# A decoder step on one core: head 0's experts chosen ahead of the sample's normalisation, head 1's among the first dot products

## The chip, the core and the metric

One Trainium2 chip, of which this kernel uses one core. The core has five engines that run their own instruction streams and meet only at semaphores: TensorE (PE; its weight loads are listed as PEld), VectorE (DVE), ScalarE (ACT), GpSimd (POOL) and SyncE (SP). Sixteen DMA engines move data between HBM and the on-chip memory SBUF; TensorE writes its sums to eight PSUM banks. The metric is the device time of one execution in microseconds (us), as a median over runs.

## What is computed

One inference step of a one-layer decoder, for 256 prompt rows (two tiles of 128) and 8 sample rows, all in float32: modulated normalisation, an input projection, attention and a matrix memory side by side, an output projection, then a mixture of experts. The change lies between the output projection and the mixture. Cut to that, the reference is:

```python
x  = layer_norm(ALPHA * x + g1 * (mixed @ w_out), ln1_g, ln1_b)
h2 = standardize(x) * (1.0 + sc2) + sh2
# peer_rows, for each row of h2, 8 heads
qry  = (h @ w_query).reshape(R, 8, 2, 128)
half = einsum('rpsd,snd->rpsn', qry, sub_keys)          # 2 x 128 scores a head
half_s, half_i = top_k(half, 16)                        # 16 best of each half
cand_s = half_s[:, :, 0, :, None] + half_s[:, :, 1, None, :]
best_s, best_j = top_k(cand_s.reshape(R, 8, 256), 16)   # 16 experts a row and head
idx = take_along_axis(cand_i, best_j)                   # of 16384 experts
act = gelu(einsum('rd,rpkd->rpk', h, expert_u[idx]))
f   = einsum('rpk,rpkd->rd', softmax(best_s) * act, expert_v[idx])
x   = layer_norm(ALPHA * x + g2 * f, ln2_g, ln2_b)
```

## The kernel before

The program is one stream per engine, written out by hand, in the order in which each engine executes it; `q.wait_ge(sems(name), n)` and `E.wait(name)` hold a stream until a semaphore has come so far. No planner reorders anything. The stage before the change is the sample's attention: SP fetches pages of cached values (L460, groups of four, each waiting for a free slot) and TensorE adds them up in `values()`, between pieces of the output projection `y_rows(t, j)` of prompt tile t and output half j. Then comes the part at issue.

VectorE runs `norm2(t)` for tile 0, tile 1 and the sample (t = 2). Each takes the projection's sums, and normalises twice; each of the two normalisations sends a variance to GpSimd, which returns its reciprocal root by a power (`rsqrt(t)`, L527), and the second writes `H2` and counts up `h2_ready`. TensorE transposes `H2` (`h2_T`), ScalarE copies that back, and TensorE multiplies it by the query weights in chunks of 128 columns, two chunks to a head (`queries(c, ...)`): first chunks 0 to 3 for tile 0 alone, which serve heads 0 and 1, and after the sample's `h2_T(2)` the loop L1090 over chunks 0 to 7 for the rest of the rows. `scores(n)` multiplies by the keys. The unit n is a head of tile 0 (0 to 7), of tile 1 (8 to 15), or all heads of the sample (16).

VectorE's `topk(n, part)` chooses unit n's 16 experts in 11 parts; part 10 gives the indices (`idx_ready`) and a spread copy of them (`vidx_arg`), which TensorE's `pick_rows(n)` puts in another order; `rows_picked(n)` stores that for the V rows (`vidx_ready`). Before the change `topk(0)` and `topk(1)` run one after the other after `norm2(2)` (L2017), then come `dots(n)` and `weights_of(n)` for every unit. `dots(n)` multiplies each gathered row of `expert_u` by `H2`, one per expert, and from unit 1 on has one part of the next unit's `topk` after each of the first 11.

GpSimd issues all gathers, in one fixed order, one indirect DMA of 128 rows of 4 KB (512 KB) for each expert of a unit, 264 for U and 256 for V by the page. The ring in SBUF holds 8 gathers of U and 8 of V (`UR = 8`). A U slot is free when its dot product is done (`u_slot_free`). V slots lie where query weights were: the first four count as free when chunks 0 to 3 of L1090 are done, the next four after chunks 4 to 7 (`v_slot_free`, L1098); from then on a V slot is freed by TensorE's weighted sum `add_rows(n, k)`, which needs the weights of unit n. Ahead of its gathers GpSimd runs all six `rsqrt` (L572).

Of the kernel before, what the change touches and what calls it, by code (L numbers as in the profile page):

```python
# [235 lines left out]
def build(nc, A, O):  # L236
    ctx = ExitStack()
    with ctx:
# [107 lines left out]
        vidx_bank, wT_bank = bank[1][:, 256:256 + PK], bank[1][:, 384:512]  # L346
# [44 lines left out]
        WQ_LATE = MOD[:, DM:5 * DM]  # L391
# [30 lines left out]
        def _(q):  # L422
# [43 lines left out]
            for c in range(16):  # L466
# [48 lines left out]
        def _(q):  # L515
# [56 lines left out]
            for t in range(3):  # L572
                rsqrt(t)
                rsqrt(t)
# [38 lines left out]
            q.wait_ge(sems("h2_ready"), 3)  # L613
# [27 lines left out]
        def _(q):  # L641
# [341 lines left out]
            def y_rows(t, j, between=None):  # L983

                for k in range(KT):
# [19 lines left out]
            def values_between(j):  # L1005

                def between(k):
                    if (j, k) in ((0, 5), (1, 4)):
                        values()
                return between  # L1010
# [15 lines left out]
            E.op(m, "gate_mm")  # L1026

            E.wait("smem_ready")
            mix_T(2, 4)
# [7 lines left out]
            def h2_T(t):  # L1037

                rows = P if t < 2 else NB
                E.wait("h2_ready")  # L1040
                for k in range(KT):
                    m = tr(bank[4 + k // 4][:, (k % 4) * rows:(k % 4 + 1) * rows], H2[0:rows, t, k * P:(k + 1) * P])
                E.op(m, "tail_mm")

            def scores(n):

                if n >= 2:
                    q.wait_ge(sems("scores_used"), n)
                    q.wait_ge(sems("q_out"), 2 * (min(n, PH - 1) + 3))
                for e in range(2):  # L1050
# [3 lines left out]
            def pick_rows(n):  # L1054

                q.wait_ge(sems("vidx_arg"), n + 1)
                q.wait_ge(sems("scores_used"), 2)
                if n:
                    q.wait_ge(sems("vidx_ready"), n)
                E.op(mm(vidx_bank, XI[n % 2], cst[:, C_GRP:C_GRP + PK]), "vidx_mm")  # L1060
# [9 lines left out]
            h2_T(0)  # L1070
            q.wait_ge(sems("sk_in"), 16)
            for e in range(2):
                m = tr(bank[2][:, e * P:(e + 1) * P], SKN[:, e * P:(e + 1) * P])
            E.op(m, "tail_mm")
            E.wait("h2T_out")
# [5 lines left out]
            E.wait("h2T_out")  # L1081
            q.wait_ge(sems("q_out"), 2)
            scores(0)
            q.wait_ge(sems("q_out"), 4)
            h2_T(1)
            scores(1)
            E.wait("h2T_out")
            h2_T(2)
            E.wait("h2T_out")
            for c in range(8):  # L1090
# [8 lines left out]
                if c == 3:  # L1099
                    pick_rows(0)  # L1100
# [87 lines left out]
        def _(q):  # L1188
# [178 lines left out]

            for t in range(3):
                r0, rows = t * P, (P if t < 2 else NB)
                b0 = 0  # L1370
                if t == 2:
# [6 lines left out]
                    store(O["m_sample"].rearrange("o b h -> (o b) h"), sM[0:NB, :])  # L1378
                E.wait("tail_mm")
# [7 lines left out]
            def h2T_out(t):  # L1387

                r0, rows = t * P, (P if t < 2 else NB)
                E.wait("tail_mm")  # L1390
                for e in range(2):
                    m = a.activation(HTv[:, 4 * e:4 * e + 4, r0:r0 + rows],
                                     bank[4 + e][:, 0:4 * rows].rearrange("p (k r) -> p k r", k=4), ACT.Copy)
                    if e == 0:
                        E.op(m)
                E.op(m, "h2T_out")

# [24 lines left out]
            h2T_out(0)  # L1422
            E.wait("tail_mm")
            E.op(a.activation(SKT, bank[2][:, 0:256], ACT.Copy), "h2T_out")
# [4 lines left out]
            h2_to_bank(0)  # L1429
            h2T_out(2)  # L1430
            best(0)
# [63 lines left out]
        def _(q):  # L1495
# [298 lines left out]
            q.wait_ge(sems("ln1_in"), 80)  # L1794
            E.wait("mixT_out", 2)

            def norm2(t):
# [4 lines left out]
                vec = lambda n, col: GV[sl, n * DM:(n + 1) * DM] if t < 2 else MOD[sl, col:col + DM]  # L1802
                x, y, h2 = Xv[sl, t, :], MIXv[sl, t, :], H2[sl, t, :]
                g1 = vec(0, 2 * DM)
# [249 lines left out]
```

## Time and profile before

| | us |
|---|---|
| median of 3 runs | 1114.95 |
| lowest and highest run | 1114.89, 1120.95 |
| the profiled execution, its own time | 1116.84 |
| its span, first to last instruction | 1115.1 |
| busy in it: TensorE / VectorE / GpSimd / ScalarE | 859.0 / 751.8 / 627.0 / 101.2 |

The rows further down come from the one profiled execution; its times count from the span's start. The page shows the span in 40 slices of 27.9 us, with a digit for the busy share in tenths. A timeline row is an instruction or a run of equal ones (x16): start, duration, engine, source line, operation, what it writes and reads, and in brackets the idle time before it and what ended that. A float32 matrix product shows as two instructions. PEclk is the granted TensorE clock: 1.00 is 2.4 GHz, 0.50 is 1.2 GHz.

### The profile page before, as it was taken

What the parts mean: (1) busy time and instruction counts of PE and PEld (TensorE: products, weight loads), DVE (VectorE), ACT (ScalarE), POOL (GpSimd) and SP (SyncE); (2) the same over time, 40 slices, a digit from 0 to 9 for tenths busy, and PEclk for the clock granted to TensorE, in tenths of its full rate; (3) what the DMA queues carried; (4) which work ended last, traced back from release to release, by engine and by line L of the source; (5) the groups of instructions that cost most, each with busy time, mean ns of one, the idle gap of its engine ahead of it and who ended that gap; (6) DMA issues with size and microseconds to landing.
All of it is one profiled execution on the core that took longest, in us unless ns stands there. A gap on an engine that the chain in (4) does not pass through costs nothing.

```text
span 1115.1 us, 10117 instructions
## 1 busy us (share of the span) xinstructions
PE 859.0 (77%) x3007; PEld 314.3 (28%) x3007; DVE 751.8 (67%) x1708; ACT 101.2 (9%) x320; POOL 627.0 (56%) x608
## 2 busy tenths in 40 slices
PE   2799994677798773988888777777777777777776
PEld 0475643243522373332232111111111111111111
DVE  2367889544575598876665866777786767776754
ACT  0111111471100120000000000000000000000000
POOL 0045556940000027677677677777677777777672
PEclk8899996798789997899999899999999999999999
DMA  9979999689999459999999999999999999999995
GB/s 325 388 248 372 386 393 383 251 337 333 340 320 385 170 192 399 408 410 407 408 409 410 409 410 409 409 410 410 409 410 410 410 408 410 406 406 409 407 401 209
DMA packets 141612, 413.21 MB, mean 371 GB/s; under 512 B 14891, under 2 KB 21968, under 8 KB 138452
## 3 DMA queue, kind: packets, MB, share of 16 engines
q0 software_dynamic: 76608, 278.97, 63.1%
q1 hardware_dynamic: 49828, 110.13, 27.2%
q10 hardware_dynamic: 15122, 23.47, 6.0%
q8 instruction: 24, 0.39, 0.1%
q14 instruction: 30, 0.25, 0.1%
HBM read 406.18 MB, written 6.37 MB: 370 GB/s over the span
## 4 chain that ended last, share of the span: by engine, by line
DMA 37%; POOL 20%; PE 13%; DVE 11%; issue 10%; SPq 6%; ACT 2%; ACTq 0%; POOLq 0%; DVEq 0%; PEldq 0%
POOL ring L583 17%; DMA ring<-in_expert_v,vidx 17%; DMA ring<-in_expert_u,idx 11%; PE bank L645 6%; DMA ring<-in_cache_k 6%; PE bank L648 6%; SPq L460 4%; DMA ring<-in_w_ada 3%; SPq L455 2%; DVE ring L1906 2%; DVE ra L1565 1%; PE bank L656 1%; DMA ring<-in_cache_v 1%; POOL ht L549 1%; POOL mod L547 1%
## 5 line engine op out<-in xcount | busy, mean ns | idle before, releaser
L648 PE MATMUL bank<-ring,mix 128*32 128x512 f32 (+1 forms) x1088 | 462.2, 603 | 127.5 <-DMA ring<-in_expert_v,vidx 119.0
L1906 DVE CUSTOM_DVE_ANT_0 ring<-ring,bank 128x1024 f32<-128x1024 f32 x256 | 311.4, 1219 | 169.3 <-DMA ring<-in_expert_u,idx 167.4
L583 POOL DMA_INDIRECT ring<-in_expert_u,idx x264 | 249.9, 947 | 106.2 <-issue 67.1
L583 POOL DMA_INDIRECT ring<-in_expert_v,vidx x256 | 243.4, 951 | 83.8 <-issue 58.7
L648 PEld LDWEIGHTS bank<-ring,mix 128*32 128x32 f32 (+1 forms) x1088 | 88.8, 110 | 465.2 <-DMA ring<-in_expert_v,vidx 287.8
L539 POOL TENSOR_TENSOR ra<-ra 128x1024 f32<-128x1024 f32 x32 | 75.0, 2346 | 88.8 <-DVE ra L1565 88.8
L527 POOL TENSOR_TENSOR small<-small 128x1 f32<-128x1 f32 (+1 forms) x9 | 6.0, 670 | 169.0 <-DVE small L1816 142.7
L1565 DVE TENSOR_TENSOR ra<-ring,bank 128x2048 f32<-128x2048 f32 x32 | 73.1, 2287 | 36.1 <-PE bank L645 19.7
L645 PE MATMUL bank<-ht,ring 128*128 128x264 f32 (+2 forms) x448 | 93.2, 371 | 4.6 <-DVE w L1555 2.6
L645 PE MATMUL bank<-ring,ht 128*128 128x512 f32 (+1 forms) x240 | 85.3, 636 | 2.5 <-ACT ht L1381 1.5
L645 PEld LDWEIGHTS bank<-ht,ring 128*128 128x128 f32 x448 | 79.1, 201 | 18.4 <-issue 4.8
L645 PEld LDWEIGHTS bank<-ring,ht 128*128 128x128 f32 (+1 forms) x240 | 32.5, 168 | 51.4 <-issue 49.8
L645 PE MATMUL bank<-ring,small 128*9 128x512 f32 x192 | 30.6, 758 | 16.3 <-DMA ring<-in_w_ada 15.9
L648 PE MATMUL bank<-ring,lt 128*8 128x512 f32 x256 | 34.0, 634 | 11.7 <-DMA ring<-in_cache_v 11.3
L1577 DVE TENSOR_REDUCE w<-ra 128x32 f32<-128x1024 f32 x32 | 38.9, 1214 | 2.6 <-POOL ra L539 1.5
L656 PE MATMUL bank<-cst,mix 128*128 128x128 f32 (+1 forms) x40 | 10.1, 349 | 35.3 <-DVE mix L1940 31.8
L645 PE MATMUL bank<-ht,mod 128*128 128x264 f32 x128 | 30.6, 392 | 0.0
L1448 ACT ACTIVATE small<-small 128x16 f32<-128x16 f32 (+1 forms) x17 | 3.7, 215 | 274.9 <-DVE small L1921 274.9
L645 PEld LDWEIGHTS bank<-ht,mod 128*128 128x128 f32 x128 | 23.7, 190 | 10.7 <-issue 7.0
L1906 DVE DVE_READ_ACCUMULATOR2_ANT small<- 128x1 f32 x264 | 21.8, 83 | 0.0
L1408 ACT ACTIVATE small<-small 128x16 f32<-128x16 f32 x17 | 5.3, 309 | 172.3 <-DVE small L1863 172.3
L656 PEld LDWEIGHTS bank<-cst,mix 128*128 128x128 f32 (+1 forms) x40 | 6.2, 175 | 51.5 <-DVE mix L1940 45.4
(334 smaller groups left out, 737.8 us busy)
## 6 DMA issues: line engine op xcount, KB each, us to landing
ring<-in_cache_k SPq DMA_DIRECT2D x128, 256.0 KB, 8.1
ring<-in_cache_v SPq DMA_DIRECT2D x128, 256.0 KB, 5.2
ring<-in_w_ada SPq DMA_DIRECT2D x10, 2048.0 KB, 10.6
ring<-in_w_in ACTq DMA_DIRECT2D x5, 2048.0 KB, 14.8
ring<-in_expert_u,idx POOLq DMA_INDIRECT x264, 13.2
ring<-in_w_in SPq DMA_DIRECT2D x2, 2048.0 KB, 20.5
ring<-in_w_ada ACTq DMA_DIRECT2D x2, 2048.0 KB, 10.9
ring<-in_w_out SPq DMA_DIRECT2D x2, 2048.0 KB, 12.3
```

Source lines behind the costliest of these rows:

```text
L455: pages = [q.value_load(ptab[0:1, e:e + 1]) for e in entries]
L460: q.dma_start(ring_t[:, 8192 + at:8192 + at + N], rows[bass.ds(page, 1), :, :].rearrange("g r n -> (g r) n")).then_inc(sems(f"kv{x % 4}"), 16)
L539: E.op(g.tensor_tensor(part[:, :, 0:AD // 2], part[:, :, 0:AD // 2], part[:, :, AD // 2:], ALU.add), "kp_folded")
L547: step(g.tensor_tensor(TAP[:, :, 0:SEQ - sh], QKT[:, 8:16, 0:SEQ - sh], cwv[:, :, j:j + 1].broadcast_to([P, 8, SEQ - sh]), ALU.mult))
L549: step(g.tensor_tensor(QK[:, :, sh:SEQ], QK[:, :, sh:SEQ], TAP[:, :, 0:SEQ - sh], ALU.add))
L583: nc.gpsimd.indirect_dma_start(ring_t[:, to:to + DM], None, table, bass.IndirectOffsetOnAxis(index[:, at:at + 1], 0)).then_inc(sems(f"{rin ...
L645: return nc.tensor.matmul(out, lhsT, rhs, start=start, stop=stop)
L648: return nc.tensor.matmul(out, lhsT, rhs, start=False, stop=False, skip_group_check=True)
L656: return nc.tensor.transpose(out, in_, cst[0:rows, C_EYE:C_EYE + rows])
L1565: E.op(v.tensor_tensor(KP[x % 2].rearrange("p (g n) -> p g n", g=4), pages, bank[4 + b % 2][:].unsqueeze(1).broadcast_to([P, 4, AW]), ALU. ...
L1577: E.op(v.tensor_reduce(LK[b % 2][:, x % 4 * 32:(x % 4 + 1) * 32], KP[x % 2].rearrange("p (x d) -> p x d", d=AD)[:, :, 0:AD // 2], AX, ALU. ...
L1906: E.op(v.tensor_tensor_reduce(out=u, in0=u, in1=h2, scale=1.0, scalar=0.0, op0=ALU.mult, op1=ALU.add, accum_out=w[:, k:k + 1]), "u_slot_free")
```

## The change

VectorE: `topk(0)` and `rows_picked(0)` move between `norm2(1)` and `norm2(2)`; `topk(1)` leaves the stretch ahead of the loop, and its parts come after the first 11 products of `dots(0)`, as they do for later units. TensorE: tile 0's `h2_T(0)` moves ahead, into the last half of tile 1's projection (to banks 0 and 2), of which the second half now comes after the small transposes and the gate product; the keys are transposed there too; `scores(0)` comes right after query chunk 1; `pick_rows(0)` comes before the sample's `h2_T(2)`, from bank 0. ScalarE: the copies follow that order. GpSimd: the gathers wait for two tiles of `H2` instead of three; the first 8 U gathers are issued ahead of the sample's two `rsqrt`; then U and V gathers alternate. SP: the ln1 vectors and two of the sample's vectors are loaded one group of V pages earlier, the late query weights and two ln2 vectors once tile 1 is normalised, to other places in SBUF.

```diff
@@ sync
-                elif c == 13:
+                elif c == 12:
                     q.wait_ge(sems("state_T_out"), 1)
                     load(RA[:, 2 * DM:3 * DM], A["ln1_g"].partition_broadcast(P), "ln1_in")
                     load(RA[:, 3 * DM:4 * DM], A["ln1_b"].partition_broadcast(P), "ln1_in")
+                    load(SGATE, mods[0:NB, 2 * DM:3 * DM], "ln1_in")
+                    load(SSCALE, mods[0:NB, 4 * DM:5 * DM], "ln1_in")
...
-            q.wait_ge(sems("var_ready"), 6)
-            load(MOD[0:NB, 2 * DM:3 * DM], mods[0:NB, 2 * DM:3 * DM], "ln1_in")
             q.wait_ge(sems("h2_ready"), 2)
-            load(MOD[0:NB, 3 * DM:5 * DM], mods[0:NB, 3 * DM:5 * DM], "ln1_in")
+            load(SSHIFT, mods[0:NB, 3 * DM:4 * DM], "ln1_in")
+            q.wait_ge(sems("cs_stored"), 32)
+            load(WQ_LATE.rearrange("p (k n) -> p k n", k=KT), w_q[:, :, 2 * N:3 * N], "wq_in")
+            load(RA[:, 0:DM], A["ln2_g"].partition_broadcast(P), "ln2_in")
+            load(RA[:, DM:2 * DM], A["ln2_b"].partition_broadcast(P), "ln2_in")
...
             q.wait_ge(sems("h2_ready"), 3)
-            q.wait_ge(sems("cs_stored"), 32)
-            load(WQ_LATE.rearrange("p (k n) -> p k n", k=KT), w_q[:, :, 2 * N:3 * N], "wq_in")
-            load(RA[:, 0:DM], A["ln2_g"].partition_broadcast(P), "ln2_in")
-            load(RA[:, DM:2 * DM], A["ln2_b"].partition_broadcast(P), "ln2_in")
@@ gpsimd
-            for t in range(3):
+            for t in range(2):
                 rsqrt(t)
                 rsqrt(t)
...
-            q.wait_ge(sems("h2_ready"), 3)
+            q.wait_ge(sems("h2_ready"), 2)
             E.op(g.memset(MIX[:, 0:2 * WPITCH], 0.0), "pool_zero")
             q.wait_ge(sems("blocks_used"), BO + 1)
             q.wait_ge(sems("idx_ready"), 1)
-            for k in range(PK):
+            for k in range(UR):
                 gather_u(0, k)
-                if k == UR - 1:
-                    for j in range(UR // 2):
-                        gather_v(0, j)
+            rsqrt(2)
+            rsqrt(2)
+            for k in range(UR, PK):
+                gather_u(0, k)
+                if k > UR:
+                    gather_v(0, k - UR - 1)
+            gather_v(0, UR - 1)
             for n in range(LAST - 1):
                 q.wait_ge(sems("idx_ready"), n + 2)
                 for k in range(PK):
                     gather_u(n + 1, k)
-                    if n or k >= UR // 2:
+                    if n or k >= UR:
                         gather_v(n, k)
@@ tensor
-            for j in range(2):
-                m = y_rows(1, j, values_between(j))
-            E.op(m, "y_mm")
+            y_rows(1, 0, values_between)
+            y_rows(1, 1, None, range(0, 4))
+            values()
+            h2_T(0)
             E.wait("smem_ready")
...
             E.op(m, "gate_mm")
+            E.op(y_rows(1, 1, None, range(4, KT)), "y_mm")
+            q.wait_ge(sems("sk_in"), 16)
+            for e in range(2):
+                m = tr(bank[4][:, e * P:(e + 1) * P], SKN[:, e * P:(e + 1) * P])
+            E.op(m, "tail_mm")
 
             E.wait("smem_ready")
+            E.wait("h2T_out", 2)
             mix_T(2, 4)
...
             for c in range(4):
                 if c >= 2:
                     q.wait_ge(sems("q_out"), c - 1)
                 queries(c, bank[4 + c % 2], slice(0, P))
-            E.wait("h2T_out")
-            q.wait_ge(sems("q_out"), 2)
-            scores(0)
+                if c == 1:
+                    q.wait_ge(sems("q_out"), 2)
+                    scores(0)
             q.wait_ge(sems("q_out"), 4)
             h2_T(1)
             scores(1)
+            pick_rows(0)
             E.wait("h2T_out")
             h2_T(2)
...
-                if c == 3:
-                    pick_rows(0)
@@ vector
-                    if 0 < n < LAST and k < TOPK_PARTS:
+                    if n < LAST and k < TOPK_PARTS:
                         topk(n + 1, k)
...
             norm2(1)
+            for part in range(TOPK_PARTS):
+                topk(0, part)
+            rows_picked(0)
             E.wait("y_mm")
-            q.wait_ge(sems("ln1_in"), 112)
+            q.wait_ge(sems("ln1_in"), 128)
             norm2(2)
             E.op(v.memset(ZEROS, 0.0), "setup_seen")
-            for n in range(2):
-                for part in range(TOPK_PARTS):
-                    topk(n, part)
-            rows_picked(0)
```

## Rows read from the trace of the kernel before

**Rows 1.** The page, 40 slices: busy tenths of the DMA engines, GB/s.

```profile
DMA  9979999689999459999999999999999999999995
GB/s 325 388 248 372 386 393 383 251 337 333 340 320 385 170 192 399 408 410 407 408 409 410 409 410 409 409 410 410 409 410 410 410 408 410 406 406 409 407 401 209
```

**Rows 2.** Windows, 10 us: length, busy us (instructions) by engine, clock, DMA share, GB/s.

```profile
390.00:400.00 10.00, 6.67 (x59) 6.36 (x57) 9.62 (x15) 3.04 (x7) 1.08 (x2) 1.00 0.02 5
```

**Rows 3.** Timeline of GpSimd.

```profile
353.21 1.66 POOL L527 TENSOR_TENSOR small<-small 128x1 f32<-128x1 f32 x1 [101.48 <-DVE small L1816]
...
410.86 1.06 POOL L583 DMA_INDIRECT ring<-in_expert_u,idx  x1 [8.92 <-DVE idx L1877]
...
420.94 0.93 POOL L583 DMA_INDIRECT ring<-in_expert_v,vidx  x1 [0.30 <-issue]
...
454.25 0.94 POOL L583 DMA_INDIRECT ring<-in_expert_v,vidx  x1 [2.59 <-PE bank L648]
...
1103.83 0.56 POOL L637 TENSOR_TENSOR small<-small 128x1 f32<-128x1 f32 x1 [8.58 <-DVE small L1969]
```

**Rows 4.** Timeline of VectorE.

```profile
375.42 1.29 DVE L1806 TENSOR_TENSOR mix<-bank,mod 128x512 f32<-128x512 f32 x2
...
389.66 1.28 DVE L1806 TENSOR_TENSOR mix<-bank,mod 8x512 f32<-8x512 f32 x2 [2.86 <-DMA mod<-mods]
...
395.26 1.27 DVE L1819 SCALAR_TENSOR_TENSOR x<-mix,small,ra 8x1024 f32<-8x1024 f32 x1
...
399.62 1.27 DVE L1819 SCALAR_TENSOR_TENSOR r<-mix,small,mod 8x1024 f32<-8x1024 f32 x1
...
401.47 0.42 DVE L1841 MAX8 small<-bank 128x8 f32<-128x128 f32 x2
...
409.80 0.18 DVE L1877 SCALAR_TENSOR_TENSOR idx<-small 128x16 uint32<-128x16 f32 x1
...
419.32 1.21 DVE L1906 CUSTOM_DVE_ANT_0 ring<-ring,bank 128x1024 f32<-128x1024 f32 x1
...
441.82 1.22 DVE L1906 CUSTOM_DVE_ANT_0 ring<-ring,bank 128x1024 f32<-128x1024 f32 x1
...
445.46 0.29 DVE L1940 TENSOR_TENSOR mix<-cst,small 128x128 f32<-128x128 f32 x1
```

**Rows 5.** Timeline of SP's DMA issues.

```profile
387.17 0.29 SPq L424 DMA_DIRECT2D sn<-mods  x1
...
400.92 0.40 SPq L424 DMA_DIRECT2D mod<-in_w_query  x1
```

**Rows 6.** Timeline of TensorE.

```profile
366.40 3.70 PE L645 MATMUL bank<-ring,ht 128*128 128x512 f32 x8
...
370.47 1.88 PE L645 MATMUL bank<-r,cst 128*8 128x512 f32 x4
...
375.38 0.66 PE L656 MATMUL bank<-cst,mix 8*128 8x8 f32 x8 [3.03 <-DVEq L2009]
...
385.08 1.09 PE L656 MATMUL bank<-cst,r 128*128 128x128 f32 x8
...
387.35 7.41 PE L645 MATMUL bank<-ht,ring 128*128 128x128 f32 x64 [0.95 <-ACT ht L1392]
...
402.04 9.11 PE L645 MATMUL bank<-ht,ring 128*128 128x136 f32 x64 [0.38 <-ACT ht L1392]
...
412.88 14.49 PE L645 MATMUL bank<-ht,ring 128*128 128x264 f32 x64
```

**Rows 7.** U gathers issued from 410 to 414, issue to landing.

```profile
DMA to landing us min/median/max: 4.4/5.2/5.9
```

**Rows 8.** Windows, 2 us, TensorE: length, busy us (instructions), clock, DMA share, GB/s.

```profile
310.00:312.00 2.00, 2.00 (x12) 0.50 1.06 413
...
402.00:404.00 2.00, 1.96 (x8) 0.50 0.88 240
...
454.00:456.00 2.00, 2.00 (x5) 0.50 1.02 408
```

More of the change, by code:

```diff
@@ L345, in build @@
         S_BANK = lambda n: 1 if n == 1 else 0
-        vidx_bank, wT_bank = bank[1][:, 256:256 + PK], bank[1][:, 384:512]
+        vidx_in = lambda n: bank[1 if n else 0][:, 256:256 + PK]
+        wT_bank = bank[1][:, 384:512]
         XQ, G2Q, LGQ, LBQ, YQ = (SN[:, 1024 + 256 * i:1280 + 256 * i] for i in range(5))
@@ L390, in build @@
         SLOT = [0, 1, 2, 3] + [n % 2 for n in range(4, BQ)] + [3, 2]
-        WQ_LATE = MOD[:, DM:5 * DM]
+        WQ_LATE = MOD[:, 0:4 * DM]
+        SGATE, SSCALE, SSHIFT = RA[0:NB, 5 * DM:6 * DM], MOD[0:NB, 5 * DM:6 * DM], MOD[0:NB, 4 * DM:5 * DM]
         ADA = [(0, n) for n in range(4)] + [(1 + n // 4, BA + n) for n in range(8)]
@@ L981, in _, with y_rows @@
             values()
-            def y_rows(t, j, between=None):
-                for k in range(KT):
+            def y_rows(t, j, between=None, ks=range(KT)):
+                for k in ks:
                     if between is not None:
@@ L1004, in _, with h2_T, values_between @@
             E.op(m, "y_mm")
[L1005 to L1010, printed above, removed]
+            def h2_T(t):
+                rows, b0, step = (P, 0, 2) if t == 0 else (P if t < 2 else NB, 4, 1)
+                E.wait("h2_ready")
+                for k in range(KT):
+                    m = tr(bank[b0 + step * (k // 4)][:, (k % 4) * rows:(k % 4 + 1) * rows], H2[0:rows, t, k * P:(k + 1) * P])
+                E.op(m, "tail_mm")
+            def values_between(k):
+                if k == 5:
+                    values()
             values()
             E.wait("kq_used", 2)
-            for j in range(2):
-                m = y_rows(1, j, values_between(j))
-            E.op(m, "y_mm")
+            y_rows(1, 0, values_between)
+            y_rows(1, 1, None, range(0, 4))
+            values()
+            h2_T(0)
             E.wait("smem_ready")
@@ L1036, in _ @@
                 E.op(mm(bank[6 + j][0:NB, :], cst[:, C_SEL:C_SEL + NB], YP[j]), "y_mm")
[L1037 to L1043, printed above, removed]
             def scores(n):
@@ L1049, in scores @@
                     q.wait_ge(sems("q_out"), 2 * (min(n, PH - 1) + 3))
+                if n == 2:
+                    q.wait_ge(sems("vidx_ready"), 1)
                 for e in range(2):
@@ L1068, in queries @@
                 E.op(m, "tail_mm")
[L1070 to L1074, printed above, removed]
-            E.wait("h2T_out")
             block_in(BQ)
@@ L1366, in _, with h2T_out @@
             store(O["m_prompt"].rearrange("o b h -> (o b) h"), mprev[0:1, :])
+            def h2T_out(t):
+                r0, rows = t * P, (P if t < 2 else NB)
+                b0, step = (4, 1) if t else (0, 2)
+                E.wait("tail_mm")
+                for e in range(2):
+                    m = a.activation(HTv[:, 4 * e:4 * e + 4, r0:r0 + rows],
+                                     bank[b0 + step * e][:, 0:4 * rows].rearrange("p (k r) -> p k r", k=4), ACT.Copy)
+                    if e == 0:
+                        E.op(m)
+                E.op(m, "h2T_out")
             for t in range(3):
@@ L1378, in _ @@
                     store(O["m_sample"].rearrange("o b h -> (o b) h"), sM[0:NB, :])
+                    h2T_out(0)
+                    E.wait("tail_mm")
+                    E.op(a.activation(SKT, bank[4][:, 0:256], ACT.Copy), "h2T_out")
                 E.wait("tail_mm")
@@ L1386, in _ @@
                 E.op(a.activation(YP[j], bank[6 + j][:], ACT.Copy), "mixT_out")
[L1387 to L1396, printed above, removed]
             def h2_to_bank(t):
@@ L1429, in _ @@
             h2_to_bank(0)
+            best(0)
             h2T_out(2)
-            best(0)
             for c in range(8):
@@ L1792, in _ @@
             q.sem_inc(sems("smem_ready"), 1)
-            q.wait_ge(sems("ln1_in"), 80)
+            q.wait_ge(sems("ln1_in"), 112)
             E.wait("mixT_out", 2)
@@ L1801, in norm2 @@
                 sl = slice(0, rows)
-                vec = lambda n, col: GV[sl, n * DM:(n + 1) * DM] if t < 2 else MOD[sl, col:col + DM]
+                vec = lambda n, row: GV[sl, n * DM:(n + 1) * DM] if t < 2 else row
                 x, y, h2 = Xv[sl, t, :], MIXv[sl, t, :], H2[sl, t, :]
-                g1 = vec(0, 2 * DM)
+                g1 = vec(0, SGATE)
                 for e in range(2):
@@ L1893, in rows_picked @@
                 q.wait_ge(sems("vidx_mm"), n + 1)
[L1894 removed]
+                E.op(v.tensor_copy(vtok[:, n * PK:(n + 1) * PK], vidx_in(n)), "vidx_ready")
             def dots(n):
```

12 lines of the change are left out of this document (4 added, 8 removed).

## The prediction

> **What bounds the kernel now.** I read the slices of the page first: from about 420 us to the tail the DMA engines stay at nine tenths and near 410 GB/s, slice after slice [rows 1]. That stretch fetches the experts' rows, 264 gathers of U and 256 of V, and it is limited by what it moves. So the end lies where it lies because of when that stream starts and how often it runs dry: a microsecond won or lost before 460 us should come out at the end. Next I read the windows. Between 390 and 400 us the DMA engines move 5 GB/s [rows 2]: everything waits for the first list of indices. That is the hole the change goes for.
>
> Then the chain of waits and the timelines of GpSimd, VectorE and TensorE, for what sets the first gather and the next holds. VectorE normalises tile 1 (from 375.42), then the sample (389.66 to 400.89), then chooses heads 0 and 1 (from 401.47); head 0's indices are there at 409.98 and the first gather goes out at 410.86 [rows 3, 4]. Gathers leave about every 1.26 us: eight lie between 410.86 and 420.94 [rows 3]. The first one that waits again is the 34th, V row 8 of head 0, at 454.25: it needs TensorE's first sums, which need head 0's weights, ready at 445.75 after its last dot product of 441.82 [rows 3, 4].
>
> **The change, part by part, in the profiled execution's own time.**
>
> *Loads.* SP issues two more loads of eight rows ahead of the last V pages, some 0.3 us each [rows 5]; SP's issues are on the chain there, so the last V products come up to 0.6 us later (0 if the pages wait for free slots; I take 0.6). ln1's two loads pass two groups of pages, so tile 0's normalisation starts earlier; VectorE then waits for the V products all the same, so that gives nothing. The late query weights and two ln2 rows move from 400.92 [rows 5] to about 386, into the empty stretch [rows 2]: hidden, and the DMA engines are clear before the gathers. The twelve quarter loads follow them; their reader is the end of the kernel.
>
> *TensorE ahead of the queries.* After the last V products (366.4, now 367.0) come tile 0's transposes (1.1), the small ones (0.4), the gate product (1.9), and only then the second half of tile 1's products (3.7) [rows 6]. So tile 1's sums are there at 367.0 + 1.1 + 0.4 + 1.9 + 3.7 = 374.1, and VectorE starts on them 1.3 us earlier. The sample's transposes wait for the keys' copy (about 0.4 + 0.5): 375.0 against 375.38 [rows 6]. The sample's block is thus 0.4 us earlier and ends at 384.7 where 385.08 stands [rows 6]. Two of the four query chunks (half of 7.4) and 0.9 for copy and scores put head 0's scores at 384.7 + 3.7 + 0.9 = 389.3. (The 0.9 and the 0.4 + 0.5 before it are estimates from the short copies around them.) VectorE is free at 374.1 + 11.2 = 385.3, by the sample's duration, so the scores are last.
>
> *Head 0 first.* The choice takes 8.5 us to the indices [rows 4]: 397.8, first gather 398.7, which is 12.2 us earlier. If nothing else moved, that would be the gain. Three holds follow.
>
> *First hold: GpSimd's queue.* The sample's normalisation starts after the choice and the pick, at 399.0. It needs a reciprocal root 5.6 us in (389.66 to 395.26 [rows 4]), at 404.6. But GpSimd has eight gathers ahead of it, 10.1 us, to 408.8; the power takes 0.56 [rows 3]; VectorE goes on at 409.5, 4.9 us late. The sample is done at 399.0 + 11.2 + 4.9 = 415.1 instead of 400.89. The power after gathers has a row only in the tail (0.56); the first one after long other work took 1.66 [rows 3]. I take 0.56, its nearest row; upper end 1.1 more.
>
> *Second hold: the ring.* There are eight U slots. The ninth U gather needs the first dot product done: 415.1 + 0.6 + 1.2 = 416.9. From 408.8 until then no gather goes out. The tenth U gather goes, and behind it stands V row 0, whose slot TensorE frees after the first four query chunks of tile 1 and the sample. These follow the sample's transposes: 1.2 us after it is done (402.04 against 400.89), then 9.1 [rows 4, 6]: 425.4. V row 4 needs the other four chunks, 14.5 [rows 6]: 439.9. Between lie eight gathers, 10.1 us, so GpSimd is blocked again from 435.7 to 440.1. In the kernel before, both slots were free before GpSimd came to them. This is the price I see as decisive: V gathers are put between U gathers, and the U rows behind them wait as well.
>
> *Third hold: head 0's weights.* U row 15 is the third gather after V row 4: 440.1 + 3.8 = 443.9. Gathers that start on idle DMA engines land after 4.4 to 5.9 us [rows 7]: 449.8, so the last dot product is 8.0 us later than 441.82. The second head's choice inside these dot products costs nothing more: 8.9 us (half of 401.47 to 419.32 [rows 4]) leave the stretch before the loop and enter one that waits for rows. The weights follow at the same 3.9, the 34th gather 8.5 after that: 462.2 against 454.25, 8.0 later. TensorE runs at 0.50 there now [rows 8], and is idle before it in both kernels. At 1.0 that step could be up to half shorter, 4.2; but the 33rd gather goes out at 440.1 + 14 x 1.26 = 457.7, so at most 3.2 us can come back.
>
> *Credit.* At that point 33 gathers are out in both kernels. Now the 33rd is 3.5 us old, then 4.5: the engines have 1.0 us less left to do.
>
> **Sum:** 8.0 - 1.0 = +7.0 us: 1116.84 + 7.0 = 1123.8 for the profiled execution, which stands 1.9 above the median of 1114.95; the median would be 1122. Bounds of this case: down 3.2 (clock) and 0.6 (SP), up 1.1 (power) and up to 2 of clock: 1118 to 1125.
>
> **Two rules weighed.** The Trainium skill, "DMA: Bandwidth & Descriptors", section "Rules for kernel authors", says to issue transfers early and wait for them late, since the fixed cost then overlaps. By it the change would gain its 12.2 us; no run here shows that yet, and the rows on slots speak for the holds. The Trainium skill, "GPSIMD Engine Reference", section "Instruction dispatch", puts about 6 us on the first call of a freshly loaded routine. By it the change between gathers and power, twice, would give an estimate of +12 us; the trace disagrees for a power after gathers, with 0.56 [rows 3].
>
> **Rivals.** (a) *Slow clock in the query chunks*, the one on the slower side. TensorE stands nearly idle from about 394 to 415, then has 128 products in a row, and the V slots hang on them. At 1.2 GHz eight of these take 1.96 us [rows 8], 0.245 each; at full clock 64 products of 128 columns took 7.41, 0.116 each [rows 6]. In the same chunks now, 9.1 us for 64, the clock was low at the start and the 0.142 each shows that it soon rose: about 3 us at the low level. A stretch around 311, after an idle one, was still low [rows 8], and so was the one at 455, nine us after work began. If the low clock lasts eight to ten us longer than now, the chunks lose 1 - 0.116 / 0.245, a little over half, of that: 5 us, 1127. It decides from 4 us of loss, at 1126. Against it: these dense 128-column chunks recovered quickly before. (b) *The V wait does not bind*, because slots come free sooner than I read. Then VectorE sets the pace: dot products from 415.7, 16 x 1.2 plus 8.9, end at 444, about as now; only the drained queue is gained, some 2 us: 1113. Even so the early start is not kept, which limits any gain. (c) *The early start is kept whole*: 1114.95 - 12.2 = 1103. It needs the first weights 12 us earlier, at 433, against the rows on VectorE. (d) *GpSimd pays for changing routine*, from gathers to the power and back: at the 1.1 of the rows, twice, 1124. By the second rule above, twice 6, it would be an estimated 1134. (e) *The choice is not early*, since the query weights land late: they were in use at 387.35 without a wait on a transfer [rows 6], so hardly.
>
> **How the numbers follow.** Own case 0.72; (a) 0.13; (b) 0.07; (c) 0.03; (d) with a large price 0.03; (e) 0.02, near 1134. Within 1% (11 us, about what a measurement here can tell) are my case and (b), less a share of mine whose terms add up badly: 0.78. Slower by over 1%, beyond 1126: (a), (d), (e) in good part: 0.18. Faster, below 1104: (c): 0.04. The range runs from (b) to (a): 1113 to 1128.
>
> **What will show it.** First gather near 399. A first power right behind the eighth gather, with VectorE waiting some 5 us for it. No gather between about 409 and 417, again before 425, and before 440. Low DMA slices between 400 and 445. Head 0's weights near 454 and the 34th gather near 462. I am wrong if V row 0 goes out before 420, if head 0's weights come before 446, or if the stream no longer runs near 410 GB/s afterwards.

## The result, and the profile after

The changed kernel is **slower**: 1129.24 us, the median of 4 runs (1124.31 to 1132.35), against 1117.36 for the kernel before; ratio 1.0111 [1.0082, 1.0139], so 9 to 16 us, about 12.4. A second comparison, below, gave 1.0097 [1.0067, 1.0128]. The forecast was 1122, or +7.0, with a range to 1128: the sign of the sum was right, its size was a little over half of what came. The 1117.36 is the median of the three runs of the table above and a fourth (1119.77); the forecast stood on 1114.95, so 2.4 us of the distance between 1122 and 1129.24 are in the kernel before.

The profiled execution took 1131.29 us with a span of 1129.5, against 1116.84 and 1115.1. The page first. The line answers to [rows 1]: 40 slices (now 28.2 us), GB/s moved.

```profile
GB/s 326 386 242 380 387 393 378 258 337 324 349 295 359 212 229 222 345 412 409 405 410 409 409 410 408 410 409 410 410 410 410 409 409 410 409 409 409 409 410 207
```

The hole is filled a little (212 and 229 where 170 and 192 stood), but behind it 222 and 345 stand where 399 and 408 did: the stream starts earlier and then starves: from 402 to 452 us it moves 223 GB/s on average. From the eighteenth slice on it runs near 410 as before.

The timeline of GpSimd shows the starving. Lines left out are gathers that follow each other with 0.30 or 0.31 between them.

```profile
402.40 1.06 POOL L585 DMA_INDIRECT ring<-in_expert_u,idx  x1 [12.42 <-DVE idx L1885]
...
411.89 0.93 POOL L585 DMA_INDIRECT ring<-in_expert_u,idx  x1 [0.31 <-issue]
412.85 0.56 POOL L529 TENSOR_TENSOR small<-small 8x1 f32<-8x1 f32 x1
416.59 0.55 POOL L529 TENSOR_TENSOR small<-small 8x1 f32<-8x1 f32 x1 [3.18 <-DVE small L1824]
421.16 0.99 POOL L585 DMA_INDIRECT ring<-in_expert_u,idx  x1 [4.03 <-DVE small L1914]
422.69 0.94 POOL L585 DMA_INDIRECT ring<-in_expert_u,idx  x1 [0.53 <-DVE small L1914]
431.41 0.94 POOL L585 DMA_INDIRECT ring<-in_expert_v,vidx  x1 [7.79 <-PEq L1107]
...
446.38 0.94 POOL L585 DMA_INDIRECT ring<-in_expert_v,vidx  x1 [5.34 <-PEq L1107]
...
450.10 0.94 POOL L585 DMA_INDIRECT ring<-in_expert_u,idx  x1 [0.30 <-issue]
...
469.07 0.93 POOL L585 DMA_INDIRECT ring<-in_expert_v,vidx  x1 [4.37 <-PE bank L654]
```

The first gather goes out at 402.40, 8.5 us before the 410.86 of [rows 3]. Behind the eighth stand the two powers of the sample, then the ninth gather, which waits 4.03 us for the first dot product. Then V row 0 waits 7.79 and V row 4 waits 5.34 for TensorE's query chunks (L1107), with U rows queued behind both. U row 15 goes out at 450.10, and the 34th gather at 469.07 where 454.25 stood: 14.8 later.

VectorE, answering to [rows 4]: the first power holds the sample's normalisation up by 5.24 us; the last two dot products of head 0 wait 5.82 and 1.88 for their rows; then come the weights.

```profile
413.52 1.27 DVE L1827 SCALAR_TENSOR_TENSOR x<-mix,small,ra 8x1024 f32<-8x1024 f32 x1 [5.24 <-POOL small L529]
...
417.87 1.27 DVE L1827 SCALAR_TENSOR_TENSOR r<-mix,small,mod 8x1024 f32<-8x1024 f32 x1
...
453.42 1.22 DVE L1914 CUSTOM_DVE_ANT_0 ring<-ring,bank 128x1024 f32<-128x1024 f32 x1 [5.82 <-DMA ring<-in_expert_u,idx]
...
456.53 1.22 DVE L1914 CUSTOM_DVE_ANT_0 ring<-ring,bank 128x1024 f32<-128x1024 f32 x1 [1.88 <-DMA ring<-in_expert_u,idx]
...
460.28 0.29 DVE L1948 TENSOR_TENSOR mix<-cst,small 128x128 f32<-128x128 f32 x1
```

TensorE, answering to [rows 6], with the last V products first:

```profile
368.69 1.90 PE L654 MATMUL bank<-ring,lt 128*8 128x512 f32 x16
...
392.10 0.71 PE L651 MATMUL bank<-lt,r 128*128 128x128 f32 x4 [0.37 <-ACT r L1435]
...
419.29 0.99 PE L662 MATMUL bank<-cst,r 8*128 8x8 f32 x8 [16.70 <-DVE r L1827]
420.66 10.23 PE L651 MATMUL bank<-ht,ring 128*128 128x136 f32 x64 [0.38 <-ACT ht L1381]
431.35 14.48 PE L651 MATMUL bank<-ht,ring 128*128 128x264 f32 x64 [0.45 <-ACT r L1431]
```

TensorE waits 16.70 us for the sample's rows, and the chunks that free the V slots start at 420.66 instead of 402.04. The windows of 2 us of the same stretch (length, busy us of PE, PEld, DVE, ACT, POOL, granted clock, DMA share, GB/s) show that the clock was at 1.2 GHz until about 426, and that the DMA engines stood empty before V row 0 and again before V row 4:

```profile
422.00:424.00 2.00, 2.00 (x11) 2.00 (x11) 2.00 (x7) 0.00 (x0) 1.09 (x2) 0.50 0.59 125
424.00:426.00 2.00, 2.00 (x11) 2.00 (x11) 2.00 (x9) 0.41 (x3) 0.00 (x0) 0.52 0.78 254
426.00:428.00 2.00, 2.00 (x20) 2.00 (x19) 2.00 (x8) 0.41 (x3) 0.00 (x0) 1.00 0.46 178
428.00:430.00 2.00, 2.00 (x19) 2.00 (x19) 2.00 (x8) 0.41 (x3) 0.00 (x0) 1.00 0.03 8
430.00:432.00 2.00, 1.55 (x11) 1.31 (x10) 2.00 (x8) 0.41 (x3) 0.59 (x1) 1.00 0.00 0
...
446.00:448.00 2.00, 0.81 (x6) 0.74 (x6) 1.23 (x2) 0.66 (x5) 1.32 (x2) 1.00 0.00 0
```

**One measure for all traces.** Three numbers add up to a span: the end of the last V products (368.69 + 1.90 = 370.59 here), the way from there to the 34th gather, and the rest. In the kernel before, the V products end at 366.47:

```profile
364.57 1.90 PE L648 MATMUL bank<-ring,lt 128*8 128x512 f32 x16
```

| trace | V products end | 34th gather after it | rest of the span | ratio of the times |
|---|---|---|---|---|
| before | 366.47 | 87.8 | 660.9 | 1 |
| before, again | 367.60 | 86.9 | 661.6 | one run |
| changed | 370.59 | 98.5 | 660.4 | 1.0111 [1.0082, 1.0139] |
| changed, again | 370.12 | 98.3 | 661.1 | 1.0097 [1.0067, 1.0128] |
| head 0's U rows first | 369.07 | 86.2 | 660.8 | 1.0001 [0.9981, 1.0021] |
| sample's roots on ScalarE | 373.07 | 94.3 | 661.2 | 1.0057 [1.0038, 1.0077] |
| both of these | 367.98 | 82.6 | 660.8 | 0.9959 [0.9939, 0.998] |
| choice after the sample again | 371.00 | 87.1 | 660.8 | 1.0008 [0.9991, 1.0024] |
| both, loads as before | 367.57 | 81.9 | 660.9 | 0.9942 [0.992, 0.9964] |
| 48 idle products | 367.77 | 98.2 | 661.2 | 1.0097 [1.0067, 1.0127] |
| 58 idle products | 368.88 | 95.6 | 660.7 | 1.0087 [1.0065, 1.0109] |

The rest is 660.4 to 661.6 in all eleven: **the end follows the 34th gather at a nearly fixed distance**, whatever happened before it. In the two traces of before and changed, 14.4 us of span are 4.1 ahead of the V products' end, 10.7 on the way, and -0.4 behind. The first column moves by up to 5.3 us (367.77 to 373.07) among the eight kernels with early loads, which are the same up to there; the second is where the change shows, 10.5 to 11.6 us.

### The profile page after: what moved, and what is told of

Its sections match the earlier page's. It is cut to its first block, busy times and chain, and to the rows that moved or that the text cites. A ratio compares the mean times of both kernels' runs of the same rounds, so it can differ in the third digit from the quotient of the medians.

```text
span 1129.5 us, 10116 instructions
## 1 busy us (share of the span) xinstructions
PE 862.1 (76%) x3007; PEld 319.7 (28%) x3007; DVE 752.1 (67%) x1708; ACT 101.2 (9%) x320; POOL 628.6 (56%) x608
## 4 chain that ended last, share of the span: by engine, by line
DMA 37%; POOL 20%; PE 15%; DVE 9%; issue 9%; SPq 7%; ACT 2%; ACTq 0%; POOLq 0%; DVEq 0%; PEldq 0%
POOL ring L585 16%; DMA ring<-in_expert_u,idx 15%; DMA ring<-in_expert_v,vidx 12%; PE bank L651 8%; DMA ring<-in_cache_k 6%; PE bank L654 5%; SPq L462 4%; DVE ring L1914 3%; DMA ring<-in_w_ada 3%; SPq L457 2%; DVE ra L1573 1%; PE bank L662 1%; DMA ring<-in_cache_v 1%; POOL ht L551 1%; POOL mod L549 1%
## 5 line engine op out<-in xcount | busy, mean ns | idle before, releaser
L585 POOL DMA_INDIRECT ring<-in_expert_v,vidx x256 | 242.8, 948 | 98.3 <-issue 57.5
L651 PE MATMUL bank<-ring,small 128*9 128x512 f32 x192 | 31.3, 773 | 16.2 <-DMA ring<-in_w_ada 15.8
L662 PE MATMUL bank<-cst,r 128*128 128x128 f32 (+3 forms) x72 | 10.2, 290 | 18.7 <-DVE r L1827 16.7
## 6 DMA issues: line engine op xcount, KB each, us to landing
ring<-in_w_ada ACTq DMA_DIRECT2D x2, 2048.0 KB, 10.5
ring<-in_w_out SPq DMA_DIRECT2D x2, 2048.0 KB, 12.2
```

What stands on the lines that cost most here:

```text
L585: nc.gpsimd.indirect_dma_start(ring_t[:, to:to + DM], None, table, bass.IndirectOffsetOnAxis(index[:, at:at + 1], 0)).then_inc(sems(f"{rin ...
L651: return nc.tensor.matmul(out, lhsT, rhs, start=start, stop=stop)
L662: return nc.tensor.transpose(out, in_, cst[0:rows, C_EYE:C_EYE + rows])
```

## The experiments

All keep the whole computation; the last two add products whose results nobody reads (the "idle products" of the table).

**The changed kernel again**, beside the next three on one chip.

> The changed kernel unaltered, for a second trace beside the other edits. Theory A (the holds of the gather stream make the whole loss): counted from the end of the last V products, the 34th gather goes out some 98.5 us later (469.07 against 370.59 in the first trace; 454.25 against 366.47, 87.8, in the kernel before), whatever the transfers ahead of it did; ratio to the kernel before 1.009 to 1.014. Rival B (a part of the loss lies ahead of the change, in the V pages, since the first trace was 3.5 us late there already): the last V products end 3 to 4 us later than in the kernel before again, near 370.5.

Measured 1128.33 us, 1.0097 [1.0067, 1.0128], with 98.3 us from V products to 34th gather. The loss came again, most of it in the same stretch, as theory A had it. But the V products end at 370.12, where rival B put them; what that is worth is taken up with the loads, below.

**Head 0's U rows first.** The rows 8 to 15 no longer stand behind V gathers; V rows 4 to 7 go out with the next head's U rows.

```diff
             for k in range(UR, PK):
                 gather_u(0, k)
-                if k > UR:
-                    gather_v(0, k - UR - 1)
-            gather_v(0, UR - 1)
+            for k in range(UR // 2):
+                gather_v(0, k)
...
-                    if n or k >= UR:
+                    if n or k >= UR // 2:
                         gather_v(n, k)
```

> Only the order of head 0's gathers is changed: after the sample's two roots come U rows 8 to 15 without V rows between them, then V rows 0 to 3, and V rows 4 to 7 between the next head's U rows, as in the kernel before. Theory A1 (the V rows in between, whose slots hang on the sample's queries, make most of the loss): U row 15 goes out near 433 instead of 450, head 0's weights come about 11 us earlier, the 34th gather about 87 us after the last V products; 10 to 12 us faster than the changed kernel, ratio to the kernel before 0.997 to 1.002. Rival A2 (the roots behind eight gathers and the choice ahead of the normalisation make it): at most 3 us come back, ratio 1.008 or more.

Measured 1116.84 us, 1.0001 [0.9981, 1.0021], inside 0.997 to 1.002. The timeline of GpSimd from row 13 of U to V row 0, then V row 4 and the 34th gather:

```profile
428.45 0.94 POOL L585 DMA_INDIRECT ring<-in_expert_u,idx  x1 [0.62 <-DVE small L1913]
430.38 0.94 POOL L585 DMA_INDIRECT ring<-in_expert_u,idx  x1 [0.99 <-DVE small L1913]
431.90 0.94 POOL L585 DMA_INDIRECT ring<-in_expert_u,idx  x1 [0.59 <-DVE small L1913]
433.15 0.94 POOL L585 DMA_INDIRECT ring<-in_expert_v,vidx  x1 [0.30 <-issue]
...
444.59 0.94 POOL L585 DMA_INDIRECT ring<-in_expert_v,vidx  x1 [0.30 <-PEq L1106]
...
455.25 0.93 POOL L585 DMA_INDIRECT ring<-in_expert_v,vidx  x1 [0.96 <-PE bank L653]
```

U row 15 goes out at 431.90 instead of 450.10; both V gathers that waited now wait 0.30. TensorE's chunks are hardly faster (9.92 and 14.48, for 10.23 and 14.48); only what was queued behind them has moved. The way to the 34th gather falls from 98.4 (the mean of the two changed traces) to 86.2, by 12.2 us: V gathers that wait for slots ahead of U rows, in one in-order queue, were the larger part of the loss. (This edit takes away both the waits and the V gathers themselves; the choice put back, below, parts the two.) Without them the kernel is level with the kernel before; its way is 0.7 to 1.6 us shorter, which the times don't show.

**The sample's two roots on ScalarE**, as a logarithm and an exponential, so that no power stands behind gathers.

```diff
-            rsqrt(2)
-            rsqrt(2)
...
             best(0)
+            for made in (8, 9):
+                q.wait_ge(sems("var_ready"), made)
+                E.op(a.activation(rstd[0:NB, 2:3], mv[0:NB, 5:6], ACT.Ln))
+                E.sync()
+                E.op(a.activation(rstd[0:NB, 2:3], rstd[0:NB, 2:3], ACT.Exp, scale=-0.5), "rstd_ready")
             h2T_out(2)
```

> Only the sample's two reciprocal roots move from GpSimd, where they stand behind eight gathers, to ScalarE, as a logarithm and an exponential. Theory A1: VectorE's wait of 5.2 us goes, so the sample, its queries and both V holds come 5 us earlier, and the 34th gather too: 4 to 6 us faster than the changed kernel, ratio to the kernel before 1.005 to 1.008. Rival A2 (the roots are the main cost): 9 us or more come back, ratio below 1.003. Rival C (only the clock of the query chunks sets when V slots come free): the chunks still start cold and no more than 2 us come back.

Measured 1123.54 us, 1.0057 [1.0038, 1.0077]. On VectorE the wait of 5.24 us is one of 0.55:

```profile
411.23 1.27 DVE L1830 SCALAR_TENSOR_TENSOR x<-mix,small,ra 8x1024 f32<-8x1024 f32 x1 [0.55 <-ACT small L1441]
```

The way falls by 4.1 us, to 94.3, nearly all of the 4.7 that left VectorE, and the ratio lies in A1's range. V row 0 still waits, 8.25 us: the two holds are in series, and this takes one of them away.

**Both edits together.**

> Both edits, the order of head 0's gathers and the roots on ScalarE. If the two holds are separate and in series (theory A1), head 0's weights come some 5 us earlier than with the order alone, and the 34th gather 82 to 84 us after the last V products, 4 to 6 less than in the kernel before: ratio to the kernel before 0.993 to 0.997. If the dot products with the second head's choice between them set the pace in any case (rival D), it is no faster than the order alone: 0.997 to 1.002.

Measured 1112.82 us, 0.9959 [0.9939, 0.998]: faster than either kernel, so the rival D falls. The way is 82.6 us; 12.2 and 4.1 add up to 16.3, and 15.8 came. The page shows the stream full one slice earlier than in the changed kernel (339 and 406 where 222 and 345 stood):

```profile
GB/s 324 383 249 375 386 393 392 247 324 352 335 312 383 197 282 339 406 410 406 409 409 409 409 410 409 409 409 409 410 410 409 410 409 410 409 409 409 404 408 198
```

**The kernel before again**, one look beside the next two, for the spread of the first column.

> The kernel before unaltered, one look for a second trace. Theory A: whatever the V pages do, the 34th gather goes out 87.8 us after the end of the last V products, and the span ends 660.8 us after that gather (660.4 to 661.2 in the six traces so far). Rival B: if the V products again end near 366.5, where the changed kernel's traces have 368 to 373, the change also costs 2 to 4 us ahead of its own stretch; if they end between 368 and 371, the 366.5 was chance.

1117.94 us; the way is 86.9 where the first trace had 87.8, and the rest 661.6 where 660.8 was expected. The V products end at 367.60, 1.1 later, between the marks of the two readings (366.5, and 368 to 371), so this trace alone doesn't decide between them.

**The choice after the sample's normalisation again.** With it go back the sample's powers (ahead of all gathers), the pick (behind the first four chunks) and the order of two copies on ScalarE; all else of the change is kept. The cut shows VectorE's part.

```diff
-            for part in range(TOPK_PARTS):
-                topk(0, part)
-            rows_picked(0)
             E.wait("y_mm")
...
             norm2(2)
             E.op(v.memset(ZEROS, 0.0), "setup_seen")
+            for part in range(TOPK_PARTS):
+                topk(0, part)
+            rows_picked(0)
```

> Of the changed kernel only the order of the choice is undone: head 0's experts are chosen after the sample's normalisation again, with the sample's roots ahead of all gathers and the pick between query chunks; the early scores, the early transposes, the second head's choice among the dot products, the alternating gathers and the early loads stay. Theory A1 (V slots come too late because the sample is normalised after the choice): both V holds vanish though U and V rows still alternate, first gather about 39.5 us after the V products, the 34th about 85; ratio to the kernel before 0.996 to 1.000, 10 us or more faster than the changed kernel. Rival E (alternating U and V rows is bad in itself): the 34th gather stays above 92 us and the ratio above 1.004.

Measured 1119.31 us, 1.0008 [0.9991, 1.0024]; way 87.1 where 85 was expected, first gather 41.65 us after the V products where 39.5 was. No V gather waits here:

```profile
412.65 1.06 POOL L585 DMA_INDIRECT ring<-in_expert_u,idx  x1 [11.05 <-DVE idx L1884]
...
425.21 0.94 POOL L585 DMA_INDIRECT ring<-in_expert_v,vidx  x1 [0.31 <-issue]
...
435.14 1.32 POOL L585 DMA_INDIRECT ring<-in_expert_v,vidx  x1 [0.31 <-issue]
...
458.05 0.94 POOL L585 DMA_INDIRECT ring<-in_expert_v,vidx  x1 [4.21 <-PE bank L652]
```

So A1 holds in kind, with a ratio just above its 1.000, and E falls as the cause: the place of head 0's choice, with the powers that go with it, makes the loss, by putting the sample, and with it the chunks that free V slots, behind it. It came out 2 us later than A1 had it, and the trace shows where. The first gather is 2.8 us earlier than in the kernel before (41.65 us after the V products for 44.4), but U row 15 is not (68.25 for 68.1 and 68.3 in the two traces of before): six V gathers go out ahead of it instead of four, 1.24 us each. So the alternation has a small price of its own, about 2.5 us by this count, even where no slot is waited for. The pieces that stayed, the second head's choice among the dot products and the order of TensorE's pieces, come out level with before together; this kernel doesn't tell them apart.

**Both edits, and the loads where they were** (ln1's at the thirteenth group, the sample's two vectors behind the query weights).

```diff
-                elif c == 12:
+                elif c == 13:
...
-                    load(SGATE, mods[0:NB, 2 * DM:3 * DM], "ln1_in")
-                    load(SSCALE, mods[0:NB, 4 * DM:5 * DM], "ln1_in")
...
                 weights(BQ + j, w_q, j)
+            load(SGATE, mods[0:NB, 2 * DM:3 * DM], "ln1_in")
+            load(SSCALE, mods[0:NB, 4 * DM:5 * DM], "ln1_in")
...
-            q.wait_ge(sems("ln1_in"), 112)
+            q.wait_ge(sems("ln1_in"), 80)
```

> The version with both edits (order of head 0's gathers, roots on ScalarE), and ln1's loads back behind the page group where the kernel before has them, the sample's two vectors behind the query weights. Theory B1 (SP's two more issues ahead of the last V pages cost about 0.6 us): within 1 us of the version with both edits, ratio to the kernel before 0.993 to 0.997. Rival B2 (moving the ln1 loads ahead of two page groups costs 2 us or more): ratio 0.992 or less.

Measured 1112.19 us, 0.9942 [0.992, 0.9964], the lowest of all, and within 1 us of the version with early loads, as B1 had it. The two intervals overlap, so what the early loads cost isn't shown by the times. The traces bound it: from ScalarE's copy of the state (301.55 us in before, 305.09 in changed) to the V products' end it is 64.6 to 64.9 us in three traces with loads as before, and 63.1 to 68.5 in eight with early loads, 65.8 on average. About 1 us, then, with a wide spread. Counted from the span's start, the V products end 2.6 us later on average in the eight than in the three; 1.6 of this is there already at that copy, which stands ahead of every edit (301.55 to 302.95 in the three, 301.66 to 306.44 in the eight). So rival B of the first experiment is right by about 1 us; whether the 1.6 is more than chance isn't shown.

**Idle products against the slow clock**, 48 in one kernel and 58 in a second one, of 128 columns each, between the pick and the sample's transposes.

```diff
             E.wait("h2T_out")
+            for _ in range(48):
+                mm(bank[4][:, 0:P], cst[:, 0:P], cst[:, 0:P])
             h2_T(2)
```

> The changed kernel with 48 more products of 128 columns on TensorE (results unused) ahead of the sample's transposes, while it waits for the sample's rows, so that its query chunks find the clock at 2.4 GHz. Theory C1 (the slow start of the chunks is a small term): chunks 0 to 3 take 7 to 8 us instead of 10.2, the V slots come 2 to 3 us earlier and so does the 34th gather, 95.5 to 96.5 us after the V products; ratio to the kernel before 1.006 to 1.009. Rival C2 (the low clock is most of the loss that was not forecast, 4 us or more with the weights' step after it): 94.5 us or less, ratio below 1.005.

Measured 1127.12 us, 1.0097 [1.0067, 1.0127], way 98.2: nothing gained. But the test missed its aim. The products ended 3.0 us before the transposes, and the granted clock was down again for the chunks (TensorE's timeline, then windows):

```profile
399.61 13.76 PE L651 MATMUL bank<-cst 128*128 128x128 f32 x96
416.38 1.02 PE L662 MATMUL bank<-cst,r 8*128 8x8 f32 x8 [3.02 <-DVE r L1829]
417.78 9.99 PE L651 MATMUL bank<-ht,ring 128*128 128x136 f32 x64 [0.38 <-ACT ht L1383]
```

```profile
414.00:416.00 2.00, 0.00 (x0) 0.00 (x0) 1.96 (x2) 0.00 (x0) 0.32 (x1) 0.93 0.18 72
416.00:418.00 2.00, 1.24 (x9) 1.15 (x10) 1.84 (x5) 0.29 (x2) 0.00 (x0) 0.50 0.30 104
418.00:420.00 2.00, 2.00 (x10) 2.00 (x11) 2.00 (x10) 0.00 (x0) 1.12 (x2) 0.50 0.52 170
```

With 58 the gap is 0.9 us.

> As with 48 extra products, but 58, so that TensorE works up to within a microsecond of the sample's rows (with 48 it stood idle for 3.0 us ahead of them, the clock fell again and the chunks took 9.99 us). Theory C1: the clock stays at 2.4 GHz, chunks 0 to 3 take 7 to 8 us, the V slots and the 34th gather come 2 to 3 us earlier, 95.5 to 96.5 us after the V products; ratio to the kernel before 1.006 to 1.009. Rival C3 (V rows do not follow the chunks one to one): the chunks are faster, the 34th gather stays within 1 us of 98.4.

Measured 1127.55 us, 1.0087 [1.0065, 1.0109], way 95.6.

```profile
378.67 1.92 PE L651 MATMUL bank<-ring,ht 128*32 128x512 f32 x16 [1.47 <-ACT ht L1405]
380.77 1.92 PE L651 MATMUL bank<-ring,ht 128*32 128x512 f32 x16 [0.18 <-PE bank L651]
...
399.20 15.87 PE L651 MATMUL bank<-cst 128*128 128x128 f32 x116
415.98 0.66 PE L662 MATMUL bank<-cst,r 8*128 8x8 f32 x8 [0.91 <-DVE r L1829]
417.01 9.35 PE L651 MATMUL bank<-ht,ring 128*128 128x136 f32 x64 [0.38 <-ACT ht L1383]
```

```profile
418.00:420.00 2.00, 2.00 (x13) 2.00 (x13) 2.00 (x8) 0.32 (x3) 1.47 (x2) 0.62 0.62 162
420.00:422.00 2.00, 2.00 (x11) 2.00 (x11) 2.00 (x9) 0.10 (x2) 0.40 (x1) 0.53 0.81 260
```

Of the 2.8 us against the unaltered kernel, 1.5 come from the sample's projection, long before the idle products: its two groups took 1.92 us each, and 2.55 and 2.82 in the changed trace, where the clock fell to 0.50 in the middle of them. That differs from trace to trace (3.51 and 1.92 in before) and is no work of the edit. The remaining 1.2 are the transposes (0.66 for 0.99) and the first chunks (9.35 for 10.23). So the way lies in C1's 95.5 to 96.5 by luck: the chunks gave 0.9 us, not 2 to 3. C3 falls: the 1.2 us gained ahead of V row 0 came through to the 34th gather. The clock still fell to 0.62 and 0.53 inside the chunks, so a run of them wholly at 2.4 GHz wasn't seen. The rows bound what it could give: 64 products of 128 columns took 7.41 at 1.00 [rows 6], so 64 of 136 columns take an estimated 7.9, and 10.23 can lose 2.4 at most. The step from the weights to the 34th gather takes 8.5 us in before and changed alike, so it has no part in the loss. C2's 4 us are out by these rows.

## Why the prediction was right in kind and too low in size

The steps held, one after the other, up to the 34th gather, and none of the rivals was the cause. What failed is the credit behind it; what was sized too low, above all, is the second hold. The forecast counted from V products that end at 367.07; they ended 3.5 us later, so that much is added to its times here.

| step | forecast + 3.5 | measured | late |
|---|---|---|---|
| first gather | 402.2 | 402.40 | 0.2 |
| VectorE goes on after the first power | 413.0 | 413.52 | 0.5 |
| chunks start | 419.8 | 420.66 | 0.9 |
| V row 0 | 429.1 | 431.41 | 2.3 |
| V row 4 | 443.6 | 446.38 | 2.8 |
| U row 15 | 447.4 | 450.10 | 2.7 |
| head 0's last dot product | 453.3 | 456.53 | 3.2 |
| head 0's weights ready (460.28 + 0.29) | 457.2 | 460.57 | 3.4 |
| 34th gather | 465.7 | 469.07 | 3.4 |

- **Query weights and scores** (TensorE's new order): right. Scores at 392.10 to 392.81 against a forecast of 392.8.
- **First hold**, VectorE 4.9 us late behind eight gathers: 5.24, since one gather took 1.48 and two took 1.06 where most take 0.94. The roots on ScalarE confirm its price: 4.1 of the sum.
- **Second hold**, the V slots: right in place and kind, and the order that takes the V gathers out of the way gave back 12.2. It was mis-sized by 1.9, the most of any term: V row 4 is 2.8 late where the chunks started 0.9 late. The first four chunks took 10.23 where the forecast had 9.11, as before (1.1); TensorE then stood 0.45 for a copy of ScalarE, where the forecast had nothing; and 0.55 us pass from the end of the second four (431.35 + 14.48 = 445.83) to the gather at 446.38, where the forecast had 0.2 (439.9 and 440.1). The 1.1 is rival (a) in small: the granted clock stayed at 0.50 until about 426, over 5 us into the chunks, while in the kernel before it was rising in the third and fourth microsecond (the line below follows that of 402 in [rows 8]). The prediction noted that TensorE would stand idle ahead of the chunks, and had up to 2 us of clock among its bounds, but nothing in its sum.

```profile
404.00:406.00 2.00, 2.00 (x14) 0.75 1.05 411
```

- **Third hold**: U row 15 landed 6.4 us after its issue; the forecast took the upper value of 5.9.
- **SP's loads**: forecast 0.6, measured about 1 in a spread that doesn't allow more to be said.
- **The credit of 1.0 us** is the step that failed outright. It said that the engines have less left to do when the 33rd gather is older at the moment the 34th goes out. In the changed kernel it was older still than forecast, 5.3 us for 3.5 in the first trace of before, and the rest of the span was 660.4 and 661.1 against 660.9 and 661.6: 0.5 less on average, where two traces of one kernel lie 0.7 or 0.8 apart. Over all eleven traces the rest doesn't follow that age: it is 660.9 on average in the six with 4.9 to 5.3 us, and 661.0 in the five with 1.9 to 3.5. So the traces show no credit of that size; why not, no run shows.

Together: 8.0 forecast at the 34th gather plus 3.4 of small terms gives 11.4, which is the 10.7 of the way in these two traces and the 0.6 put down for the loads. Of it the forecast took 1.0 off again as the credit. The case's own bounds ended at 1125, since they held only named unknowns (1.1 for the power, up to 2 for the clock); many small terms of one sign weren't allowed for. The range went to 1128 with rival (a), and 1129.24 lies outside it by less than the 2.4 us by which the kernel before measured more than its 1114.95. So the likeliest case by name, within 1%, came out at its edge: 1.0111, and 1.0097 in the second comparison.

**The rivals.** (a) Slow clock: present in the rows, but 1.1 us over the forecast in the chunks, not 5; and all that the clock can cost in them is an estimated 2.4 (above). Its 0.116 a product at full clock was of 128 columns; the chunks have 136, which makes 0.123. (b) The V wait doesn't bind: wrong here (7.79 and 5.34). The kernel in which that wait is taken away came out level with before, some 2 us short of the gain that the rival gave it. (c) Start kept whole: no; counted from the V products, the first gather came 12.6 us earlier (31.8 for 44.4, in the changed kernel as in the mended ones), and the best versions keep 5.2 and 5.9 of them. (d) A routine change on GpSimd: the power directly behind eight gathers took 0.56 us (412.85). By the Trainium skill, "GPSIMD Engine Reference", section "Instruction dispatch", a first call of a freshly loaded routine takes about 6 us. Nothing of that size shows here; whether either routine counted as freshly loaded at that point, no run shows. (e) The choice is not early: it was.

The other rule that was weighed, to issue a transfer early and wait for it late (the Trainium skill, "DMA: Bandwidth & Descriptors", section "Rules for kernel authors"), is not shown wrong by this. In the changed kernel the first gather went out earlier and the kernel was 1.1% slower; with the U rows first and the roots elsewhere the same early start gave 0.4 to 0.6%. What the sentence leaves out is the queue: an early transfer that has to wait for a slot holds back what stands behind it.

## What to carry to other kernels

When work is moved ahead in one in-order queue, list what stands behind it in every queue that it passes, with the resource each entry waits for: here a choice moved ahead of 11 us of normalisation pushed back the chunks that free ring slots, and the rows that the next step needed stood behind gathers into those slots. Put the entries that the critical chain needs first, and a small operation that others wait for on an engine without a long queue. And find one event whose distance to the end is the same in several traces: it turns every experiment into one subtraction.

## What had not been expected of the hardware

- TensorE's granted clock fell from 1.00 to 0.50 after a pause of 3.0 us behind 13.76 us of dense products, and dipped to 0.53 after 15.87 us of them, a pause of 0.9, eight small transposes (0.66) and a pause of 0.38. It also fell inside the sample's projection (2.55 and 2.82 us instead of 1.92 and 1.92 in the changed trace) in nine of the eleven traces; the two without it are that of the choice put back and that of the 58 products.
- The power directly behind eight gathers took 0.56 us. In the tail, after the long run of gathers, the first power took 0.56 in both traces of the kernel before [rows 3] and 1.66 in all nine others, those among them whose powers stand ahead of all gathers or on ScalarE too. What decides isn't known. The line is from the version with both edits:

```profile
1099.58 1.66 POOL L640 TENSOR_TENSOR small<-small 128x1 f32<-128x1 f32 x1 [8.55 <-DVE small L1979]
```
- The two roots on ScalarE took four table loads of 1.28 us, but VectorE waited only 0.55 and 0.54 for them, since the loads and the logarithm ran, for the most part, beside the normalisation.
